# Decoder block with PEER experts on eight cores: casts spread evenly, two decodings one round earlier, a second tile for x, routings ending ten slots ahead

## The edit

Casts: 52 are issued by the end of attention, spread over all rounds (before: 48 over 14 rounds). GpSimd then waits until all early gate products are evicted, and issues the other 12 one in seven slots (before: 50 at once, then one in five slots from slot 18). In AHEAD's slots a cast also waits for the products with VT. Decodings 1 and 3 start in rounds 7 and 12 instead of 8 and 13. In the prefix, x is narrowed alternately into DW[1] and XB. The stores of the first two chunks of gates go to the end of the attention program. `route_end` is ten slots ahead of a block's first gate product (before: five). Unused paths (`by_pool`) go.

```diff
-CAST_OWN = 48
-CAST_GATES = 50
-CAST_ROUNDS = 14
+CAST_OWN = 52
 EXP_AT = [5, 8, 10, 13, 15]
-DECODE_AT = [5, 8, 10, 13, 15]
+DECODE_AT = [5, 7, 10, 12, 15]
...
     if b in FIRST:
         return 128 * (pass_of(b) - 2) + 120
-    return quad_slot(32 * b) - 5
+    return quad_slot(32 * b) - 10
...
             for c in range(4 * PASSES[0]):
-                store_gates(c)
                 if c == 0:
                     load_xnt(0)
+                if c >= EARLY // 2:
+                    store_gates(e, c)
...
         def expert_pool(g, pcnt, casts):
-            for u in range(EARLY, 8 * PASSES[0]):
-                if by_pool(u):
...
-                if u == 16:
-                    casts_to(g, casts, CAST_GATES)
+            g.wait_ge(g_ev, 32 * PASSES[0])
...
-                if 18 <= i < 128 and i % 5 == 3:
-                    casts_to(g, casts, min(NP0, CAST_GATES + (i - 18) // 5 + 1))
+                if i < 128 and i % 7 == 2:
+                    if 16 < i < AHEAD:
+                        g.wait_ge(v_mm, (i - 16) // 2)
+                    casts_to(g, casts, min(NP0, CAST_OWN + i // 7 - 1))
...
+        def narrowed(c):
+            return DW[1][:, 0:D] if c < NCH and c % 2 == 1 else XB[:]
...
+                if o == NBLK:
+                    for x in range(EARLY // 2):
+                        store_gates(e, x)
...
                 g.wait_ge(ld_x[c % 4], 16 * (c // 4 + 1))
-                if c > 0:
+                if c > NCH:
                     g.wait_ge(xtr_mm, c)
-                g.tensor_copy(out=XB[:], in_=XT[c % 4][:]).then_inc(xb_ok, 1)
+                elif c > 1:
+                    g.wait_ge(xtr_mm, c - 1)
+                g.tensor_copy(out=narrowed(c), in_=XT[c % 4][:]).then_inc(xb_ok, 1)
...
             narrow(0)
+            narrow(1)
             stat(0)
...
-                narrow(c + 1)
+                if c + 2 <= NCH:
+                    narrow(c + 2)
...
-                    casts_to(g, casts, CAST_PRE + (CAST_OWN - CAST_PRE) * min(o + 1, CAST_ROUNDS) // CAST_ROUNDS)
+                    casts_to(g, casts, CAST_PRE + (CAST_OWN - CAST_PRE) * (o + 1) // NBLK)
```

More of the change, by code:

```diff
@@ L124, in stored_scores @@
     return sum(1 for x in range(1, o) if x not in TAKE_AT)
[L127 to L134, removed]
 def keys_in(o):
@@ L351, in build @@
         tr_mm, idxt_ok, oh_ok, gm, g_ev = sem("tr_mm"), sem("idxt_ok"), sem("oh_ok"), sem("gm"), sem("g_ev")
-        oh_raw, ohp_ok = sem("oh_raw"), sem("ohp_ok")
         t_ss, t_rs, t_out = sem("t_ss"), sem("t_rs"), sem("t_out")
@@ L362, in gated, with store_gates @@
                 e.wait_ge(a_ok, n - AHEAD)
+        def store_gates(e, c):
+            e.wait_ge(g_ev, 8 * (c + 1))
+            e.dma_start(out=g_d[c], in_=GST[c % 2][:].rearrange("p i t -> p (i t)")).then_inc(st_g[c % 2], 16)
         def expert_sync(e):
@@ L413, in store_out @@
                 e.dma_start(out=out_d[BLOCK[b] * 128:(BLOCK[b] + 1) * 128, :], in_=ACC[:, k, :]).then_inc(st_out[k], 16)
-            def store_gates(c):
-                e.wait_ge(g_ev, 8 * (c + 1))
-                e.dma_start(out=g_d[c], in_=GST[c % 2][:].rearrange("p i t -> p (i t)")).then_inc(st_g[c % 2], 16)
             un = 0
             for c in range(4 * PASSES[0]):
-                store_gates(c)
                 if c == 0:
                     load_xnt(0)
+                if c >= EARLY // 2:
+                    store_gates(e, c)
                 while un <= c + 1:
@@ L459, in expert_sync @@
                 if chunk < 64 and i - 2 >= quad_slot(8 * chunk + 7):
-                    store_gates(chunk)
+                    store_gates(e, chunk)
                     chunk += 1
@@ L477, in expert_pool @@
         def expert_pool(g, pcnt, casts):
-            for u in range(EARLY, 8 * PASSES[0]):
-                if by_pool(u):
-                    g.wait_ge(oh_raw, units_of(True, u) + 1)
-                    g.tensor_tensor(out=OH2[u % 2][:], in0=OH2[u % 2][:], in1=tok(u, 2), op=ALU.mult).then_inc(ohp_ok, 1)
-                if u == 16:
-                    casts_to(g, casts, CAST_GATES)
+            g.wait_ge(g_ev, 32 * PASSES[0])
             dec = iter(())
@@ L528, in quad @@
             u = g // 4
-            if g % 4 == 0:
-                units_ready(t, u + 1)
+            t.wait_ge(oh_ok, u + 1)
             if g >= 2:
@@ L598, in idx_evict @@
             if b >= 2:
-                units_ready(a, 8 * (b - 1))
+                a.wait_ge(oh_ok, 8 * (b - 1))
             a.activation(out=IDXT[b % 2][:], in_=PT[:, 0:384], func=AF.Copy).then_inc(idxt_ok, 1)
@@ L655, in tok @@
             return IDXT[(u // 8) % 2][:, c:c + 16].rearrange("p (a w) -> p a w", w=2).unsqueeze(2).to_broadcast([128, 8, 128, 2])
[L657 to L661, removed]
         def unit(v, stp, u):
@@ L673, in unit @@
             yield
[L674 to L677, removed]
+            v.tensor_tensor(out=OH1[u % 2][:], in0=io, in1=tok(u, 0), op=ALU.is_equal).then_inc(dve_s, stp.one())
             yield
-            if not by_pool(u):
-                v.wait_ge(dve_s, made)
-                v.tensor_tensor(out=OH2[u % 2][:], in0=OH2[u % 2][:], in1=tok(u, 2), op=ALU.mult).then_inc(oh_ok, 1)
+            v.wait_ge(dve_s, made)
+            v.tensor_tensor(out=OH2[u % 2][:], in0=OH2[u % 2][:], in1=tok(u, 2), op=ALU.mult).then_inc(oh_ok, 1)
             yield
@@ L1175, in x_transposes @@
                 for kc in range(8):
-                    tr = t.transpose(out=bank[:, kc * 128:(kc + 1) * 128], in_=XB[:, kc * 128:(kc + 1) * 128], identity=identb[:])
+                    tr = t.transpose(out=bank[:, kc * 128:(kc + 1) * 128], in_=narrowed(c)[:, kc * 128:(kc + 1) * 128], identity=identb[:])
                 tr.then_inc(xtr_mm, 1)
```

## The program it belongs to

```python
proj = rms_norm(h, norm1_g) @ w_in                    # 1024 -> 2304
mixed = concat([retention(...), sliding_window_gqa(...)])
h = h + mixed @ w_out
q = (rms_norm(h, norm2_g) @ wq)                       # 8 heads x 2 halves x 128
half_s, half_i = top_k(q . subkeys, 16)               # 128 keys per half
top_s, pos = top_k(half_s[0] + half_s[1], 16)         # 16 of 16384 experts per head
gates = softmax(top_s)
h = h + sum_k gates * gelu(u[e_k] . x) * v[e_k]
```

## The kernel as it stood

| | us |
|---|---|
| three timed runs | 3208.94, 2934.95, 2931.45 |
| profiled execution, own time | 2936.87 |
| its span, slowest core (cores 2901.2 to 2935.3) | 2935.3 |
| busy: TensorE / VectorE / ScalarE / GpSimd | 2475.3 / 1652.6 / 899.6 / 1241.3 |

### Profiler output for the unedited kernel

How to read it: one execution, slowest core, us unless ns; L and a number is a source line. 1 busy time by engine, 2 the same in 40 slices (tenths; PEclk the granted TensorE clock), 3 DMA queues, 4 the chain that set the end, 5 groups by cost and what they waited for, 6 DMA issues and landing times.

```text
span 2935.3 us, 46570 instructions; the slowest of 8 cores (2901.2 to 2935.3 us)
## 1 busy us (share of the span) xinstructions
PE 2475.3 (84%) x13701; PEld 1209.8 (41%) x13701; DVE 1652.6 (56%) x4789; ACT 899.6 (31%) x1696; POOL 1241.3 (42%) x1137
## 2 busy tenths in 40 slices
PE   3678876775536897879998998998999899999998
PEld 2344433332323343335444444444444444444444
DVE  2358886886637487868477775547777421111011
ACT  2333333332335132333242333323333331211111
POOL 3454545634400054653536635354554433333332
PEclk9889988888769998989999999999999999999999
DMA  9899999995399899896787676767766676776672
GB/s 209 218 127 145 143 141 142 148 141 98 94 188 255 253 209 214 200 260 205 233 245 222 203 242 187 232 192 243 246 200 197 204 229 191 234 208 183 183 208 86
DMA packets 411315, 569.24 MB, mean 194 GB/s; under 512 B 13888, under 2 KB 281920, under 8 KB 399936
## 3 DMA queue, kind: packets, MB, share of 16 engines
q1 hardware_dynamic: 372816, 494.36, 56.1%
q0 software_dynamic: 38256, 71.91, 21.4%
HBM read 538.50 MB, written 166.72 MB: 240 GB/s over the span
## 4 chain that ended last, share of the span: by engine, by line
PE 57%; POOL 11%; DMA 9%; DVE 8%; issue 7%; SPq 4%; ACT 2%; DVEq 0%; POOLq 0%; ACTq 0%
PE pb L550 24%; PE pb L583 24%; DMA gates<-GST 5%; POOL DW L785 4%; PE pb L535 3%; PE pr L1275 2%; POOL DW L768 2%; SPq L372 2%; SPq L381 2%; PE pr L1344 2%; DMA STAGE<-w_in 1%; POOL DW L775 1%; DMA GT<-gates 1%; POOL AT L508 1%; PE pr L1152 1%
## 5 line engine op out<-in xcount | busy, mean ns | idle before, releaser
L508 POOL TENSOR_TENSOR AT<-AT,GT 128x512 bf16<-128x512 bf16 x480 | 614.2, 1282 | 1195.5 <-ACT AT L616 1193.7
L583 PE MATMUL pb<-VT,AT 128*128 128x512 bf16 x4096 | 972.3, 381 | 44.8 <-DMA VT<-uvb 17.7
L550 PE MATMUL pb<-XNP,UT 128*128 128x512 bf16 x4096 | 991.1, 386 | 0.0
L583 PEld LDWEIGHTS pb<-VT,AT 128*128 128x128 bf16 x4096 | 402.9, 98 | 538.6 <-issue 63.6
L694 DVE TENSOR_TENSOR ACC<-pb,ACC 128x512 f32<-128x512 f32 x256 | 176.0, 688 | 763.5 <-PE pb L583 723.8
L616 ACT ACTIVATE AT<-pb 128x512 bf16<-128x512 f32 x512 | 305.7, 597 | 889.2 <-PE pb L550 888.7
L550 PEld LDWEIGHTS pb<-XNP,UT 128*128 128x128 bf16 x4096 | 392.0, 99 | 422.7 <-issue 27.2
L607 ACT ACTIVATE GST<-pb 128x512 bf16<-128x512 f32 x512 | 289.7, 597 | 550.5 <-PE pb L535 459.2
L535 PE MATMUL pb<-OH 128*128 128x128 bf16 x2048 | 191.3, 227 | 135.0 <-ACT GST L607 99.0
L671 DVE TENSOR_TENSOR OH<-IOT,IDXT 128x2048 bf16<-128x2048 bf16 x128 | 181.3, 1416 | 192.7 <-PE pb L535 128.3
L535 PEld LDWEIGHTS pb<-OH 128*128 128x128 bf16 x2048 | 150.6, 100 | 223.8 <-issue 150.2
(11 more groups left out here) (174 smaller groups left out, 2116.3 us busy)
## 6 DMA issues: line engine op xcount, KB each, us to landing
UT<-uvb SPq DMA_DIRECT2D x256, 512.0 KB, 6.3
VT<-uvb SPq DMA_DIRECT2D x64, 2048.0 KB, 13.2
uvb<-uv POOLq DMA_DIRECT2D x64, 1024.0 KB, 44.7
gates<-GST SPq DMA_DIRECT2D x64, 1024.0 KB, 8.2
GT<-gates SPq DMA_DIRECT2D x64, 1024.0 KB, 7.4
XT<-xs SPq DMA_DIRECT2D x32, 512.0 KB, 12.4
scs<-SCS SPq DMA_DIRECT2D x11, 1024.0 KB, 17.2
SC<-scs SPq DMA_DIRECT2D x11, 1024.0 KB, 12.3
```

What stands on the lines that cost most here:

```text
L508: g.tensor_tensor(out=a_v, in0=a_v, in1=GT[gg % NG][:, 0:n // 32, (i % 8) * 32:(i % 8) * 32 + 32], op=ALU.mult).then_inc(a_ok, 1)
L550: mm = t.matmul(HB[i % 2][:, 0:n], lhsT=UT[k % NU][:, i % 2, kc * 128:(kc + 1) * 128], rhs=XNP[p % 2][:, 0:PASSES[p], kc * 128:(kc + 1) * ...
L583: mm = t.matmul(VB[out_n % 3][:], lhsT=AT[sv % 2][:, x, blk * 128:(blk + 1) * 128], rhs=VT[w % NV][:, x, :], start=(x == 0), stop=(x == 15))
```

## On the chip

The edit saved 2.7% of the run time.

The changed kernel takes 2864.62 us (median of ten runs) beside 2935.86 us for the kernel before in runs of the same kind: a ratio of 0.9727, 95% interval 0.9693 to 0.9761, so faster by 2.7%. The profiled execution took 2866.39 us, its span on the slowest core (core 4) is 2864.8 us, the cores lie between 2801.2 and 2864.8.

The account below looks back on a forecast made before the run. The prediction took stores of gates behind attention to hold the kernel where the change acts most. Its terms, -50 - 18 - 4 + 5 - 8, summed to -75 us, so 2860 us, range 2810 to 2905.

Parts of the forecast that it names:

- The stores of gates, -50 us: Behind attention: three gate stores of 36.59, 20.86 and 23.00 us in the chain fall to about 10 each; -50 us.
- way to the other side: End of attention: casts stretch last rounds, gate stores wait, half of 50 us returns; 2900 us; chance within 2% 0.31.
- second condition: In attention, part of the case for 2900 us: VectorE's waits to overwrite HIF prove slack.
- The wait for HIF, -18 us: In attention: decodings 1 and 3 a round earlier remove most of VectorE's 33.5 us of waits, part slack; -18 us.
- Transposes in the passes, -8 us: In the passes: routings ending ten slots ahead remove 23.8 us of waits for I2B, less a squeezed first routing; -8 net.
- the squeeze: In each pass: the first routing goes from 21 to 16 slots beside the one-hots, leaving the routing term -8 us net.
- The prefix, -4 us: In the prefix: a second x tile removes TensorE's waits for XB, but weight pieces bound it; -4 us.
- casts at the end of attention, +5 us: In the last rounds of attention: casts issued there give back +5 us.
- Casts in the first pass, 0: In the first pass: casts every seven slots instead of five change little; 0 us.

## Review

### Why the total came out right, with its terms mis-sized

**The total.** Forecast were 2860 us in 2810 to 2905; measured were 2864.62, ratio 0.9727 (0.9693 to 0.9761). The sum was -75 us, and the medians of the eight cores' stages add up to -82.8 us (-9.8 prefix, -28.5 rounds of attention, -23.2 early gate products, +8.0 to row 128, -29.3 in the two passes behind). It is right as a sum only: the gain behind attention was put twice too large, the gains in the prefix, in attention and in the passes too small, and they cancelled. That the time lies within 5 us of 2860 is luck.

**The main cause** of the gain (80 us by the ratio of the runs, 83 us in the medians over the cores of the two profiles, by which the parts are given here) is that two stalls, one in attention and one right behind it, became shorter, 44 us of the 83: VectorE waiting for decodings in the rounds, and, behind attention, stores of gates that went slowly beside casts. About 29 us come from the routings that end ten slots ahead of their gate products instead of five: that change alone gave a ratio of 0.9898, and the second and third pass took 978.6 instead of 1007.1 us. Some 10 us come from the second tile for x in the prefix (181 to 186 us in the five profiles that have it, 194 to 197 in those that do not; it was not run by itself, so that these 10 us reach the end of the kernel is argued). The 44 us are 51.7 up to the end of the early gate products, less 8.0 by which the stretch to row 128 is longer. There, moving two decodings a round earlier and moving the casts away from the stores are two ways to largely the same microseconds: alone they gave ratios of 0.9906 and 0.9835, but each taken out of the whole change cost nothing clear (0.9747 with the casts and stores as before, about 0.974 with the decodings as before, 0.9727 with both moved).

**The stores of gates, -50 us: the step that failed.** Behind attention the gates are copied into two tiles in turn, and a tile is free only when its store has landed. The prediction took three stores of 37, 21 and 23 us down to 10 each, since no cast would be issued beside them. With the casts and the two first stores moved, and nothing else, that is what happened: ScalarE's wait for a free tile went from 54 to 2 us, and the stage of the early gate products went from 175.4 to 124.7 us, 50.7 less. In the whole change it went to 152.2, 23.2 less. What was overlooked is that an issued cast is not a landed one: the casts land about 12 us apart, 52 of them were issued by the end of attention, but attention now ends 38 us earlier (739.2 instead of 777.5 us), and two to six of them land after that. Where the last landed 14 us late the stage took 133.7 us, at 28 to 33 us late 139 to 144, at 63 to 67 us late 163 to 166, with first stores of 24 to 32 us. The prediction had this as its way to the other side ("the first gate stores wait behind them, so that half of the 50 us comes back"); that half came back, and other terms paid for it. Its second condition, that the waits for a decoding would prove slack, did not come about. Issuing the same casts over 14 rounds instead of 16 did bring the stage down to 123 to 131 us, yet the kernel stayed at 0.9744, and attention ended 11.5 us later (median of the cores of one profile, in which one core was late). The kernel lets eight casts be outstanding; with this schedule GpSimd stood still for 21 to 112 us on seven cores until a cast landed, and three rounds grew to 43 to 46 us. With the 16 rounds of the change only two cores wait so, 20 and 5 us. How much of these waits is on the path was not separated.

**The wait for HIF, -18 us.** HIF is the tile through which VectorE's routing hands its indices to GpSimd's decoding. VectorE's two waits for a decoding before it could write HIF, 33.5 us, were taken as half slack. They were almost wholly on the path: with the decodings alone moved the two rounds fell from 52.6 and 51.7 to 35.9 us each, and the rounds as a whole by 27.3. The right mechanism with too small a size. As a term beside the casts it was worth about nothing, which an independent sum cannot show.

**Transposes in the passes, -8 us.** Taken were 23.8 us of waits for the decoded indices, less what a squeezed first routing would cost. Measured, with the routings ending ten slots ahead and nothing else changed, were -28.5 us in the second and third pass and nothing clear up to row 128. The mis-sized part is what was taken off for the squeeze, 16 us for which no row stood: the first routing of a pass has 16 slots instead of 21, and the eight rows where it ended before fell from 43 to 34 us. The wait itself was real, but it was not the whole: on the core whose passes were compared, 27 us were gained (1011 to 984), of which the wait for the decoded indices was 17.1, the wait for gated rows 4.6 and the wait for one-hots 1.5 us; 4.7 us less busy time came with a granted clock of 0.99 instead of 0.97 in the second pass. TensorE's waits for one-hots nearly kept their sum (18.6 and 17.1 us) but became eight short ones instead of two long ones.

**The prefix, -4 us, and casts at the end of attention, +5 us.** The prefix, in which TensorE waited for x to be narrowed, was taken as bound by the loads of weights. They bound only part of it: TensorE's waits for the narrowed x fell from 80 to 54 us (core 4), and the prefix gained 9.8 us. The last three rounds, 117.8 us before, lasted 106.4 in the changed kernel; against the kernel that has the decodings but the casts as before (35.9, 33.2, 33.6) they are 3.7 us longer, near the 5 foreseen.

**Casts in the first pass, 0.** With the casts and the two first stores moved, and nothing else, the stretch from the early gate products to row 128 changed by -1.6 us. In the whole change it is 8.0 us longer between medians, 483.7 and 491.7. But the single cores spread there from 476 to 493 us before and from 476 to 502 after, and the medians of their own stretches are only 2.1 us apart (485.9 and 488.0), so it is not shown that anything was lost. The slowest core after had loads of VT of 38 and 33 us in its chain there; what made them long stays open.

The stores show what a cast beside them costs, although the casts are in another queue: the first four stores of gates, 1 MB each, take 5 to 11 us where no cast is outstanding and 21 to 55 us where five are outstanding at the store's issue (all kept traces). The Trainium skill states in "DMA: Bandwidth & Descriptors", section "Queues, rings and completion order", that each DMA engine serves the queues that have work in turns, a packet at a time. The traces agree in kind, by the two ranges just given.

### What to carry to other kernels

Terms of a sum that use the same resource do not add: work out for each what the resource does if the others hold too, here where the queued casts land once attention is shorter. Count a background DMA as gone when it has landed, not when it is issued, and look for a stretch where the DMA engines idle just ahead of one where they are full. A bounded queue stops the engine that fills it: issuing earlier helps only while there is room. A late hand-over can cost more than the wait that names it (27 us against 17 here), and a price that is taken off for a side effect needs a row as much as the gain does.

### What the runs showed of the hardware

A casting DMA of 1 MB written, 2 MB read, landed 12 us behind the one before it in attention (median; changed kernel, core 4), where the DMA share is 0.98 to 1.0, and the time from issue to landing grew from 20 us for the first to about 100 us for the last ones: issue ran ahead of landing. In the changed kernel's profile the four cores of one die landed their last casts 14 to 33 us after attention and those of the other 63 to 67 us, for the same program and a granted clock that differed by 0.004 between the dies (0.944 and 0.940); with only the casts and the two first stores moved the two dies landed alike, from 5 us before the end of attention to 6 us after it. Per cast, from the fourth landing to the last, this is 11.9 to 12.3 us on the one die and 13.0 to 13.3 on the other in the first profile, and 12.3 to 12.5 on both in the second. Why one die's casts lag is not known.
